# A hybrid encoder layer: tail passes of one and three tiles instead of two and two, and row pairs dealt out anew

## The chip, the cores and the metric

The kernel runs on one core of one Trainium2 chip. The metric is the time of one execution in microseconds (us) on the device; lower is better. Everything is float32 unless said otherwise.

## The reference

One layer of an encoder over 512 tokens of width 1024. After an input LayerNorm it computes

```python
z = h @ w_in + b_in               # Fourier groups | dilated q,k,v | memory q | 3 x 1024 gates
y_a = Re(FFT2(z_fourier)) @ w_a   # 512 -> 1024
y_b = dilated_attention(z) @ w_b  # 256 -> 1024
y_c = memory_attention(z) @ w_c   # 512 -> 1024
merged = sigmoid(g0)*y_a + sigmoid(g1)*y_b + sigmoid(g2)*y_c
h = LN1(ALPHA*h + merged @ w_o)
q = (h @ w_pq)                    # 8 heads x (64 + 64)
s1, s2 = q1 @ sub_keys1.T, q2 @ sub_keys2.T           # 128 keys each
v1, i1 = top_k(s1, 16); v2, i2 = top_k(s2, 16)
sc, ic = top_k(v1[:, None] + v2[None, :], 16)         # of 256 sums
expert = i1[ic // 16] * 128 + i2[ic % 16]             # one of 16384
act = gelu(u_tab[expert] . h)                         # 8 x 16 = 128 experts a token
y = sum(softmax(sc) * act * v_tab[expert])
out = LN2(ALPHA*h + y)
```

`u_tab` and `v_tab` have 16384 rows of 1024 numbers (67 MB each).

## The kernel before

Tokens are held in four tiles of 128 (tile r has tokens r, r+4, ...). Four engines and SyncE, which issues DMAs, run programs of their own, written out by hand, that meet at semaphores. TensorE (PE) writes results into eight banks of PSUM in the order of one list of units; each unit has a reader, ScalarE ("act") or VectorE ("dve"), and a bank is filled again when its reader is done (`Units`, L108; `plan`, L175).

**The tail** follows the attentions. It goes over token tiles in two passes g, `GROUPS` (L50): tiles 0, 1, then tiles 2, 3. A pass has, for each of 8 column blocks j and 3 branches b, a gate unit `G` (8 products with a weight block as the stationary and the tokens of the pass, 256 columns, as the moving operand) and a branch unit `Yo` (4, 2 or 4 products); in order G, G, Yo, Yo (`gate_units`, L128). ScalarE takes G through a sigmoid, VectorE multiplies and adds into `merged` (L1163). Then the output product `WO`, four weight chunks by token tile (L752), which VectorE adds to h; then `first_norm` (L1195), one LayerNorm for each tile; transposes of the new h (`h1T`); and for 8 heads the query product `Q` and the scores `SC` (L764 to L778). `tail_units` (L151) gives the whole order: pass 0 up to WO, the first 8 gate units of pass 1, the queries of pass 0, the other gate units of pass 1, WO of pass 1, queries of pass 1. Each pass loads all its weights anew, by chunks of up to 1 MB, through a ring of four slots, of three from pass 1 on; SyncE asks for a chunk when the slot's last user is complete (`chunk_plan`, L246; `load`, L471). A float32 product appears in the profile as two records, a transpose as one.

**The experts** are found in two ways. Tiles 0 and 1 (`GATHER`) read the 128 rows that each token picked from each table by indirect DMA: a *row pair* p is, on VectorE, the dot of h with a row of `u_tab` (`dot`, L1280) and, 21 steps later (`LAG`), the weighed addition of a row of `v_tab` into `y_acc` (`weigh`, L1298). There are 256 pairs and 277 steps, in order of a step s = 8 x tile + head, 16 pairs each; rows come through two rings of five, issued by GpSimd (POOL). At each pair with p % 16 = 6 VectorE also does the top-16 of step s + 2 (`top_halves`, `top_pairs`, L1200 to L1245), and ScalarE the softmax terms and the gelu of finished steps (`after_pairs`, L939). Tiles 2 and 3 (`DENSE`) go through both tables whole: 128 products S with the u table, of which 64 come first (`table_dots`, L812); one-hot products X (`scatter`, L818) that spread the gates over experts, 32 batches for each half; and 128 sums V with the v table into PSUM (`table_sums`, L830). The order is S(0..63), X of half 0, V and S alternating 64 times (called V0 below), X of half 1, V 64 times (V1), and the last norms.

**Where the pairs go.** VectorE's order is fixed by the counts of L66 to L73: `TAIL_PAIRS` = 32 between the units of pass 1, evenly from its unit 6 on (`tail_pairs`, L88, L1354 to L1359); `TOP_PAIRS` = 16, one after each top-16 of the dense tiles (L1361); 26 in `REST_PAIRS`, after `shares` (L1247), which waits for an exponential that ScalarE runs when it has taken S(47) (`HELD`, L968); 10 in each X phase (`X_PAIRS`); 112 in V0 and 71 in V1 (`V_PAIRS`).

```python
for n, key in enumerate([key for key in dve_tail if key[1] == 1]):
    tail_unit(key)
...
    pairs(tail_pairs(n - 1) if n else 0, tail_pairs(n))
first_norm(1)
```

Of the kernel before, what the change touches and what calls it, by code (L numbers as in the profile page):

```python
# [271 lines left out]
def build(nc, x, mem, rel_bias, ln0_g, ln0_b, w_in, b_in, w_a, w_b, w_c, w_mem_kv, w_o,  # L272
# [10 lines left out]
    with ctx:  # L283
# [320 lines left out]
        def _(pe):  # L604
# [132 lines left out]
            def tail_unit(key):  # L737
                what, g = key[0:2]
                lo = place(g) if what != "ET" else 0
                toks = slice(lo, lo + GW)  # L740
                if what == "G":
                    j, b = key[2:]
                    w = chunk(chunk_of(key))
                    product(key, bank(key, 0, GW), [(w[:, k, (j % 2) * P:(j % 2 + 1) * P], hT[:, k, toks])
                                                    for k in range(DK)])
                elif what == "Yo":
# [704 lines left out]
```

## Time and profile before

| | us |
|---|---|
| median of 3 executions | 1941.82 |
| lowest, highest | 1940.89, 1942.91 |
| the profiled execution itself | 1940.42 |
| its span in the profile | 1938.6 |

```profile
PE 1752.5 (90%) x7748; PEld 1324.9 (68%) x7748; DVE 1273.0 (66%) x2650; ACT 202.5 (10%) x422; POOL 640.3 (33%) x536
## 2 busy tenths in 40 slices
PE   7999999998999699999558899999999867899993
PEld 6588878887888578888457766666666567644441
DVE  3342184113065969994998877767876889876667
...
PEclk9999999999999889999877899999999977899997
DMA  6624201452388957777953399999999942599995
```

Times in the rows are us from the start of the span. The first line is busy time, share of the span and instructions of each engine (PEld is PE's loading of weights, DVE VectorE, ACT ScalarE, POOL GpSimd). Below it the span is cut into 40 slices of 48.5 us; a digit is the busy share of a slice in tenths, PEclk the granted clock of PE in tenths, DMA the mean share of the 16 DMA engines. The tail's first pass lies in slices 6 to 9, its second in slices 9 to 14, S in slices 14 to 19, the X phases in slices 20 to 22 and 32 to 34. In a row, "arena" is the one large array in which almost all tiles lie, so a row is told apart by its line number, shape and time.

### The profile page before, as it was taken

To read this page: it belongs to the slowest core of one execution; us is meant where nothing else is said; L and a number is where in the kernel's file an instruction comes from. 1 tells how busy PE (TensorE), PEld (TensorE's weight loads), DVE (VectorE), ACT (ScalarE), POOL (GpSimd) and SP (SyncE) were. 2 spreads that over 40 slices of the span, in tenths; PEclk is the share of its full clock that TensorE was granted. 3 is DMA by queue.
4 is the path that set the end of the run, shared out by engine and by line. 5 is a ranking of instruction groups with operands and counts; after the bars stand their busy time and mean duration, and the time that the engine had idled before them with its cause. 6 is when DMAs were issued, how large, how long until landed. Compare 5 with 4: busy or idle time off the path is not lost.

```text
span 1938.6 us, 20568 instructions
## 1 busy us (share of the span) xinstructions
PE 1752.5 (90%) x7748; PEld 1324.9 (68%) x7748; DVE 1273.0 (66%) x2650; ACT 202.5 (10%) x422; POOL 640.3 (33%) x536
## 2 busy tenths in 40 slices
PE   7999999998999699999558899999999867899993
PEld 6588878887888578888457766666666567644441
DVE  3342184113065969994998877767876889876667
ACT  1101042000212021111100011101110100000000
POOL 1000000000023512223732377556566622475431
PEclk9999999999999889999877899999999977899997
DMA  6624201452388957777953399999999942599995
GB/s 215 228 66 136 81 2 59 150 170 94 126 264 310 387 193 249 238 253 287 393 179 96 124 402 409 409 409 409 394 409 409 409 152 66 174 410 409 409 406 207
DMA packets 193840, 493.88 MB, mean 255 GB/s; under 512 B 14104, under 2 KB 92953, under 8 KB 193445
## 3 DMA queue, kind: packets, MB, share of 16 engines
q0 software_dynamic: 74672, 271.55, 37.0%
q1 hardware_dynamic: 119068, 221.01, 31.9%
q8 instruction: 62, 1.02, 0.2%
q14 instruction: 38, 0.30, 0.0%
HBM read 489.32 MB, written 7.90 MB: 256 GB/s over the span
## 4 chain that ended last, share of the span: by engine, by line
PE 48%; DMA 19%; DVE 18%; POOL 8%; issue 6%; ACT 0%; SPq 0%; DVEq 0%; ACTq 0%
PE ps L615 47%; DMA arena<-in_v_tab_dram,experts 17%; DVE arena L1308 6%; POOL arena L580 4%; POOL arena L589 4%; DVE arena L1286 3%; DMA arena<-in_w_mem_kv_dram 1%; PE ps L627 1%; DMA arena<-in_u_cols_dram 1%; DVE i L1209 1%; DMA arena<-in_w_in_dram 1%; DVE arena L1275 1%; DVE pos L1224 1%; DVE v L1208 1%; DVE best L1223 1%
## 5 line engine op out<-in xcount | busy, mean ns | idle before, releaser
L615 PE MATMUL ps<-arena 128*128 128x256 f32 (+5 forms) x6272 | 1526.2, 406 | 100.6 <-DVE arena L1276 66.6
L615 PEld LDWEIGHTS ps<-arena 128*128 128x128 f32 (+2 forms) x6272 | 1116.8, 186 | 501.2 <-issue 254.5
L580 POOL DMA_INDIRECT arena<-in_u_tab_dram,experts x256 | 328.0, 1281 | 937.4 <-DVE dots L1286 540.3
L1308 DVE SCALAR_TENSOR_TENSOR arena<-arena,coef 128x1024 f32<-128x1024 f32 x254 | 326.9, 1287 | 95.8 <-DMA arena<-in_v_tab_dram,experts 94.9
L1286 DVE CUSTOM_DVE_ANT_0 arena<-arena 128x1024 f32<-128x1024 f32 x256 | 312.9, 1224 | 82.5 <-DMA arena<-in_u_tab_dram,experts 82.5
L589 POOL DMA_INDIRECT arena<-in_v_tab_dram,experts x256 | 301.1, 1176 | 141.8 <-DVE arena L1308 88.4
L865 ACT ACTIVATE arena<-ps 128x256 f32<-128x256 f32 (+1 forms) x204 | 87.9, 438 | 715.2 <-PE ps L615 660.4
L615 PE MATMUL ps<-hotg,arena 128*128 128x64 bf16 x768 | 99.0, 302 | 29.6 <-DVE hotg L1276 29.6
L615 PEld LDWEIGHTS ps<-hotg,arena 128*128 128x128 bf16 x768 | 91.9, 146 | 33.0 <-DVE hotg L1276 32.3
L1171 DVE TENSOR_TENSOR arena<-arena,ps 128x256 f32<-128x256 f32 x32 | 13.4, 420 | 124.9 <-PE ps L615 124.9
L865 ACT ACTIVATE arena<-ps,bT 128x256 f32<-128x256 f32 (+1 forms) x68 | 36.5, 537 | 350.9 <-PE ps L615 350.9
L1347 DVE TENSOR_TENSOR arena<-ps,arena 128x512 f32<-128x512 f32 x64 | 44.1, 690 | 26.1 <-PE ps L615 26.1
L627 PE MATMUL ps<-ident,arena 128*128 128x128 f32 x208 | 29.9, 297 | 24.0 <-DVE arena L1036 18.0
L615 PE MATMUL ps<-hT_low,w_high 128*128 128x512 f32 x128 | 50.0, 391 | 0.0
L615 PE MATMUL ps<-hT_high,w_high 128*128 128x512 f32 x128 | 49.8, 389 | 0.0
L615 PE MATMUL ps<-hT_high,w_low 128*128 128x512 f32 x128 | 49.8, 389 | 0.0
L573 POOL DMA_DIRECT2D arena<-in_ln_g_dram x1 | 0.5, 547 | 141.5 <-PE ps L615 141.5
L1275 DVE TENSOR_TENSOR arena<-iota_x,keyT 128x1024 bf16<-128x1024 bf16 x64 | 44.3, 692 | 2.2
L627 PEld LDWEIGHTS ps<-ident,arena 128*128 128x128 f32 x208 | 26.2, 154 | 25.5 <-DVE arena L1036 18.8
L1109 DVE CUSTOM_DVE_ANT_0 arena<-ps,arena 128x512 f32<-128x512 f32 (+1 forms) x32 | 16.6, 556 | 39.9 <-PE ps L615 39.8
L937 ACT ACTIVATE act<-dots 128x16 f32<-128x16 f32 x16 | 3.4, 213 | 335.3 <-DVE dots L1286 335.3
L1168 DVE TENSOR_TENSOR arena<-arena,ps 128x256 f32<-128x256 f32 x16 | 6.7, 420 | 44.9 <-PE ps L615 44.4
(129 smaller groups left out, 812.3 us busy)
## 6 DMA issues: line engine op xcount, KB each, us to landing
arena<-in_u_cols_dram SPq DMA_DIRECT2D x128, 512.0 KB, 6.7
arena<-in_v_tab_dram SPq DMA_DIRECT2D x128, 512.0 KB, 6.8
arena<-in_w_in_dram SPq DMA_DIRECT2D x37, 1024.0 KB, 5.4
arena<-in_w_o_dram SPq DMA_DIRECT2D x8, 1024.0 KB, 6.9
arena<-in_w_pq_dram SPq DMA_DIRECT2D x8, 1024.0 KB, 6.4
beta_copies<-beta_rows SPq DMA_DIRECT2D x1, 4608.0 KB
arena<-in_w_mem_kv_dram SPq DMA_DIRECT2D x4, 1024.0 KB, 19.0
arena<-in_w_a_dram SPq DMA_DIRECT2D x8, 512.0 KB, 5.2
```

The source lines that it names most:

```text
L580: nc.gpsimd.indirect_dma_start(out=u_ring[:, n % ROWS, :], out_offset=None, in_=u_tab[0], in_offset=bass.IndirectOffsetOnAxis(ap=experts[: ...
L589: nc.gpsimd.indirect_dma_start(out=v_ring[:, n % ROWS, :], out_offset=None, in_=v_tab[0], in_offset=bass.IndirectOffsetOnAxis(ap=experts[: ...
L615: return nc.tensor.matmul(dst, lhsT, rhs, start=start, stop=stop, skip_group_check=True)
L627: last = nc.tensor.transpose(bank(key, n * P, (n + 1) * P), src, ident[:])
L865: nc.scalar.activation(dst, src, func, **kw).then_inc(done, 1)
L1208: c.link(*[nc.vector.max(v12[:, x, lo:hi], half(src, x)) for x in range(2)])
L1209: c.add(*[nc.vector.max_index(i12[:, x, lo:hi], v12[:, x, lo:hi], half(src, x)) for x in range(2)])
L1223: c.link(nc.vector.max(best[:, s, lo:hi], src))
L1275: nc.vector.tensor_tensor(hot2[:, n % 2], iota_x[:], wide(keyT[:, 1, :], KEYS), ALU.is_equal)
L1286: nc.vector.tensor_tensor_reduce(row, row, h[:, GATHER[s // HEADS], :], 1.0, 0.0, ALU.mult, ALU.add, dots[:, s % 2, k:k + 1]).then_inc(u_u ...
L1308: nc.vector.scalar_tensor_tensor(out=y_acc, in0=row, scalar=by, in1=y_acc, op0=ALU.mult, op1=ALU.add).then_inc(v_used, 1)
L1347: nc.vector.tensor_tensor(mine, bank(key).rearrange("p (e t) -> p e t", t=BT), mine, ALU.mult).then_inc(done, 1)
```

## The change

`GROUPS` becomes tile 0 alone and then tiles 1, 2 and 3: a pass has 128 and then 384 columns. `GATHER` and `DENSE` stay tiles 0, 1 and tiles 2, 3. The second pass has 24 Yo and 12 WO units; its scores are two units a head, one for the dense tiles and one for tile 1; its norm is one call over three tiles. The attended values, `merged`, `sig`, `part`, `qT` and `y_acc` get new places and sizes in the arena (`y_acc` is now the columns of tile 0 in hT), and since the attended values of tiles 1 to 3 lie where the ring of the u table will be, SyncE waits for the last Yo before the first table load. Of the row pairs 56 instead of 32 go to the tail, 8 instead of 16 to the top-16 phase, 4 instead of 10 to each X phase, 118 instead of 112 to V0, and 61 instead of 71 are left for V1.

```diff
--- before.py
+++ after.py
...
-GROUPS = ((0, 1), (2, 3))
-GATHER = GROUPS[0]
-DENSE = GROUPS[1]
+GROUPS = ((0,), (1, 2, 3))
+WIDTHS = tuple(len(tiles) * P for tiles in GROUPS)
...
 LAG = TOPK + 5
 PAIRS_IN = GN * TOPK + LAG
 TOP_AT = 6
-TAIL_PAIRS = 32
-TOP_PAIRS = DN
+TAIL_PAIRS = 56
+TOP_PAIRS = 8
 REST_PAIRS = 26
-X_PAIRS = (10, 10)
-V_PAIRS = (112, PAIRS_IN - TAIL_PAIRS - TOP_PAIRS - REST_PAIRS - sum(X_PAIRS) - 112)
+X_PAIRS = (4, 4)
+V_PAIRS = (118, PAIRS_IN - TAIL_PAIRS - TOP_PAIRS - REST_PAIRS - sum(X_PAIRS) - 118)
 FIRST_TOPS = 6
-TAIL_UNITS = 32
+TAIL_UNITS = 36
 HELD = 48
...
+    return [(("WO", g, c, r), "dve") for c in range(4) for r in range(len(GROUPS[g]))]
+def score_units(g, n):
+    return [(("SC", g, n, part), "act") for part in range(len(score_tiles(g)))]
+def score_tiles(g):
+    return (DENSE, GROUPS[1][0:1]) if g else (GROUPS[0],)
...
-    out = [(("h1T", g, r, q), "act") for r in range(GT) for q in range(2)]
+    out = [(("h1T", tile, q), "act") for tile in GROUPS[g] for q in range(2)]
     for n in range(HEADS):
         out.append((("Q", g, n), "act"))
         if n >= 1:
-            out.append((("SC", g, n - 1), "act"))
-    return out + [(("SC", g, HEADS - 1), "act")]
+            out += score_units(g, n - 1)
+    return out + score_units(g, HEADS - 1)
...
-        o_1 = at(56, 10).rearrange("p (k s) -> p k s", k=10)
-        merged = at(66, 8).rearrange("p (k s) -> p k s", k=DK)
-        sig = at(74, 4).rearrange("p (b s) -> p b s", b=SIGS)
-        part = at(78, 2).rearrange("p (b s) -> p b s", b=2)
-        qT = at(80, 2).rearrange("p (b s) -> p b s", b=2)
+        o_0 = at(56, 5).rearrange("p (k s) -> p k s", k=10)
+        merged = at(66, 12).rearrange("p (k s) -> p k s", k=DK)
+        sig = at(78, 6).rearrange("p (b s) -> p b s", b=SIGS)
+        part = at(84, 3).rearrange("p (b s) -> p b s", b=2)
+        qT = at(61, 3).rearrange("p (b s) -> p b s", b=2)
         scores = [at(170, 16).rearrange("p (s k) -> p s k", s=GN), at(88, 16).rearrange("p (s k) -> p s k", s=DN)]
...
-        y_acc = hT[:, 4:8, 0:GW]
+        y_acc = hT[:, :, 0:P]
...
-        o_0 = at(152, 10).rearrange("p (k s) -> p k s", k=10)
+        o_1 = at(146, 15).rearrange("p (k s) -> p k s", k=10)
...
             for i in range(15, len(chunks)):
                 load(i)
+            wait_full(sp, ("Yo", 1, DK - 1, 2))
...
-                    product(key, bank(key, 0, GW), [(w[:, k, (j % 2) * P:(j % 2 + 1) * P], hT[:, k, toks])
-                                                    for k in range(DK)])
+                    product(key, bank(key, 0, WIDTHS[g]), [(w[:, k, (j % 2) * P:(j % 2 + 1) * P], hT[:, k, tokens(g)])
+                                                           for k in range(DK)])
...
-                    r, q = key[2:]
-                    tile = GROUPS[g][r]
-                    pe.wait_ge(h1_ready, g * GT + r + 1)
+                    tile, q = key[1:]
+                    pe.wait_ge(h1_ready, tile + 1)
...
-                        wait_done(pe, ("h1T", g, GT - 1, 1))
-                    product(key, bank(key, 0, GW), [(w[:, k, (n % 2) * P:(n % 2 + 1) * P], hT[:, k, toks])
-                                                    for k in range(DK)])
+                        wait_done(pe, ("h1T", GROUPS[g][-1], 1))
+                    product(key, bank(key, 0, WIDTHS[g]), [(w[:, k, (n % 2) * P:(n % 2 + 1) * P], hT[:, k, tokens(g)])
+                                                           for k in range(DK)])
...
-                    n = key[2]
+                    n, half = key[2:]
...
-                    for r in range(GT):
-                        last = mm(bank(key, r * 2 * KEYS, (r + 1) * 2 * KEYS), query(g, n)[:, r * P:(r + 1) * P],
+                    for i, tile in enumerate(score_tiles(g)[half]):
+                        r = tile - GROUPS[g][0]
+                        last = mm(bank(key, i * 2 * KEYS, (i + 1) * 2 * KEYS), query(g, n)[:, r * P:(r + 1) * P],
                                   KK[:], True, True)
...
-                    n = key[2]
-                    take(key, scores[g].rearrange("p (r n) k -> p r n k", r=GT)[:, :, n, :],
-                         bank(key).rearrange("p (r k) -> p r k", r=GT))
+                    n, half = key[2:]
+                    if g == 1 and half == 0:
+                        take(key, scores[1].rearrange("p (r n) k -> p r n k", r=GT)[:, :, n, :],
+                             bank(key).rearrange("p (r k) -> p r k", r=GT))
+                    else:
+                        take(key, scores[0][:, g * HEADS + n, :], bank(key, 0, 2 * KEYS))
...
-            top_pairs = lambda e: TAIL_PAIRS + min(TOP_PAIRS, e * 3 // 10)
+            top_pairs = lambda e: TAIL_PAIRS + min(TOP_PAIRS, e * TOP_PAIRS // HELD)
...
                     if b == 0:
-                        nc.vector.tensor_tensor(merged[:, j, :], sig[:, n % SIGS, :], bank(key, 0, GW), ALU.mult
+                        nc.vector.tensor_tensor(into, sig[:, n % SIGS, 0:m], bank(key, 0, m), ALU.mult
                                                 ).then_inc(done, 1)
                     else:
-                        c.link(nc.vector.tensor_tensor(part[:, n % 2, :], sig[:, n % SIGS, :], bank(key, 0, GW),
-                                                       ALU.mult))
+                        c.link(nc.vector.tensor_tensor(gated, sig[:, n % SIGS, 0:m], bank(key, 0, m), ALU.mult))
                         wait_done(dve, ("Yo", g, j, b - 1))
-                        nc.vector.tensor_tensor(merged[:, j, :], merged[:, j, :], part[:, n % 2, :], ALU.add
-                                                ).then_inc(done, 1)
+                        nc.vector.tensor_tensor(into, into, gated, ALU.add).then_inc(done, 1)
...
-                for r, tile in enumerate(GROUPS[g]):
-                    wait_done(dve, ("WO", g, 3, r))
-                    layer_norm(h_tile, [tile], c, gain_in, 64, h1_ready)
+                wait_done(dve, ("WO", g, 3, len(GROUPS[g]) - 1))
+                layer_norm(h_tile, list(GROUPS[g]), c, gain_in, 64, h1_ready)
...
-                g, i = divmod(s, DN)
-                wait_done(dve, ("SC", g, i % HEADS))
+                if s < GN:
+                    wait_done(dve, ("SC", s // HEADS, s % HEADS, s // HEADS))
+                else:
+                    wait_done(dve, ("SC", 1, s % HEADS, 0))
...
-                pairs(TAIL_PAIRS + i, TAIL_PAIRS + i + 1)
+                pairs(TAIL_PAIRS + TOP_PAIRS * i // DN, TAIL_PAIRS + TOP_PAIRS * (i + 1) // DN)
```

## Rows read from the trace of the kernel before

**Rows 1.** The page: moved GB/s in 40 slices, shares of the chain of waits
```profile
GB/s 215 228 66 136 81 2 59 150 170 94 126 264 310 387 193 249 238 253 287 393 179 96 124 402 409 409 409 409 394 409 409 409 152 66 174 410 409 409 406 207
...
PE 48%; DMA 19%; DVE 18%; POOL 8%; issue 6%; ACT 0%; SPq 0%; DVEq 0%; ACTq 0%
```

**Rows 2.** Stretches: length, busy us per engine (records), granted clock, DMA share, GB/s
```profile
323.50:463.20 139.70, 138.64 (x640) 121.54 (x640) 19.78 (x47) 10.42 (x22) 0.00 (x0) 1.00 0.43 136
526.40:626.40 100.00, 99.39 (x460) 86.95 (x458) 56.01 (x151) 20.99 (x36) 29.74 (x27) 1.00 0.82 275
631.40:668.20 36.80, 26.36 (x112) 21.93 (x110) 36.28 (x75) 0.40 (x2) 21.95 (x21) 0.94 1.03 384
668.20:685.00 16.80, 3.96 (x17) 3.19 (x17) 12.76 (x41) 2.39 (x4) 1.88 (x2) 0.50 0.80 302
...
893.20:987.00 93.80, 53.77 (x248) 45.71 (x246) 84.27 (x164) 12.62 (x27) 61.01 (x51) 0.80 0.94 361
1102.60:1553.60 451.00, 440.98 (x1536) 291.97 (x1536) 344.39 (x601) 47.42 (x100) 285.44 (x226) 0.99 1.01 402
1677.80:1907.60 229.80, 225.53 (x512) 93.82 (x512) 157.82 (x211) 3.83 (x8) 123.74 (x113) 1.00 1.01 399
```

**Rows 3.** Timeline of PE, 323 to 500: start, us, operation, records, idle before
```profile
323.53 110.77 PE L615 MATMUL ps<-arena 128*128 128x256 f32 x512 [0.69 <-DVE arena L1135]
...
468.52 21.22 PE L615 MATMUL ps<-arena 128*128 128x256 f32 x88 [5.33 <-DMA arena<-in_w_in_dram]
489.57 1.91 PE L627 MATMUL ps<-ident,arena 128*128 128x128 f32 x16
```

**Rows 4.** Timeline of DVE, 604 to 676
```profile
636.36 0.48 DVE L1208 MAX8 v<-arena 128x8 f32<-128x128 f32 x2
...
644.67 0.41 DVE L1180 SCALAR_TENSOR_TENSOR arena<-arena,ps 128x256 f32<-128x256 f32 x1
645.00 1.22 DVE L1286 CUSTOM_DVE_ANT_0 arena<-arena 128x1024 f32<-128x1024 f32 x1
...
646.14 1.28 DVE L1308 SCALAR_TENSOR_TENSOR arena<-arena,coef 128x1024 f32<-128x1024 f32 x1
647.34 0.41 DVE L1180 SCALAR_TENSOR_TENSOR arena<-arena,ps 128x256 f32<-128x256 f32 x1
...
668.23 1.27 DVE L1016 BATCH_NORM_STATS2 stats<-arena 128x6 f32<-128x512 f32 x2
...
669.78 0.15 DVE L1021 TENSOR_SCALAR rs<-moments 128x1 f32<-128x1 f32 x1
...
672.65 1.28 DVE L1033 SCALAR_TENSOR_TENSOR arena<-arena,moments 128x1024 f32<-128x1024 f32 x1
```

**Rows 5.** Timeline of PE's weight loads, 245 to 252
```profile
245.13 1.86 PEld L615 LDWEIGHTS ps<-arena 128*128 128x128 f32 x16 [1.03 <-issue]
```

**Rows 6.** DMA issues, KB each and us to landing, 330 to 430, then 631 to 668
```profile
arena<-in_w_in_dram SPq DMA_DIRECT2D x9, 1024.0 KB, 5.3
...
arena<-in_w_pq_dram SPq DMA_DIRECT2D x3, 1024.0 KB, 17.2
```

**Rows 7.** The page: costliest groups, busy us, mean ns of one
```profile
L1347 DVE TENSOR_TENSOR arena<-ps,arena 128x512 f32<-128x512 f32 x64 | 44.1, 690 | 26.1 <-PE ps L615 26.1
```

**Rows 8.** Timeline of DVE, 850 to 990
```profile
892.17 0.42 DVE L1255 TENSOR_REDUCE gate_sum<-gate 128x16 f32<-128x256 f32 x1 [20.36 <-ACT gate L970]
...
911.72 0.23 DVE L1294 SCALAR_TENSOR_TENSOR coef<-gate,gate_inv,act 128x16 f32<-128x16 f32 x1 [5.31 <-ACT act L937]
```

**Rows 9.** Timeline of PE, 980 to 1120
```profile
995.84 3.09 PE L615 MATMUL ps<-hotg,arena 128*128 128x64 bf16 x24
998.75 3.09 PE L615 MATMUL ps<-arena 128*128 128x64 bf16 x24
1003.98 3.12 PE L615 MATMUL ps<-hotg,arena 128*128 128x64 bf16 x24 [2.14 <-DVE hotg L1276]
```

**Rows 10.** Timeline of DVE, 1880 to 1938.6
```profile
1922.15 2.47 DVE L1382 SCALAR_TENSOR_TENSOR arena<-arena,ps 128x1024 f32<-128x1024 f32 x2
```

More of the change, by code:

```diff
@@ L236, in chunk_of @@
     what, g = key[0:2]
+    if what == "h1T":
+        return None
     if what == "G":
@@ L438, in wait_done, with tokens, attended_of @@
             eng.wait_ge(emptied[units.reader[key]], units.ordinal[key])
-        def place(g):
-            return GROUPS[g][0] * P
+        def tokens(g):
+            return slice(GROUPS[g][0] * P, GROUPS[g][0] * P + WIDTHS[g])
+        def attended_of(r):
+            return o[0] if r == 0 else o[1][:, :, (r - 1) * P:r * P]
         def query(g, n):
-            return qT[:, (g * HEADS + n) % 2, :]
+            return qT[:, (g * HEADS + n) % 2, 0:WIDTHS[g]]
         def score_of(s):
@@ L738, in tail_unit @@
                 what, g = key[0:2]
-                lo = place(g) if what != "ET" else 0
-                toks = slice(lo, lo + GW)
                 if what == "G":
@@ L749, in tail_unit @@
                     at_o, n = ((0, 4), (4, 2), (6, 4))[b]
-                    product(key, bank(key, 0, GW), [(w[:, k, (j % 2) * P:(j % 2 + 1) * P], o[g][:, at_o + k, :])
-                                                    for k in range(n)])
+                    product(key, bank(key, 0, WIDTHS[g]), [(w[:, k, (j % 2) * P:(j % 2 + 1) * P], o[g][:, at_o + k, :])
+                                                           for k in range(n)])
                 elif what == "WO":
@@ L911, in tail_unit @@
                     n = 2 * GA[0] + 8 * b + j
-                    take(key, sig[:, at_n % SIGS, :], bank(key, 0, GW), ACT.Sigmoid, bias=bT[:, n:n + 1])
+                    take(key, sig[:, at_n % SIGS, 0:WIDTHS[g]], bank(key, 0, WIDTHS[g]), ACT.Sigmoid, bias=bT[:, n:n + 1])
                 elif what == "h1T":
-                    r, q = key[2:]
-                    tile = GROUPS[g][r]
+                    tile, q = key[1:]
                     take(key, hT[:, 4 * q:4 * q + 4, tile * P:(tile + 1) * P], quads(bank(key)))
@@ L1132, in take_attended @@
                 rows = slice(HD * (hd % 2), HD * (hd % 2) + HD)
-                cols = slice((r % GT) * P, (r % GT + 1) * P)
-                nc.vector.tensor_copy(o[r // GT][rows, 4 + hd // 2, cols], bank(key, 0, P)[rows])
-                nc.vector.tensor_copy(o[r // GT][:, 6 + hd, cols], bank(key, P, 2 * P)).then_inc(done, 1)
+                nc.vector.tensor_copy(attended_of(r)[rows, 4 + hd // 2, :], bank(key, 0, P)[rows])
+                nc.vector.tensor_copy(attended_of(r)[:, 6 + hd, :], bank(key, P, 2 * P)).then_inc(done, 1)
             dve.wait_ge(beta_out, 16)
@@ L1314, in gathered_norm @@
                 dve.wait_ge(v_used, (i + 1) * HEADS * TOPK)
-                quarters = h[:, t, :].rearrange("p (a b) -> p a b", a=4)
-                c.link(nc.vector.scalar_tensor_tensor(out=quarters, in0=quarters, scalar=ALPHA, in1=y_acc,
+                parts_of = h[:, t, :].rearrange("p (a b) -> p a b", a=DK)
+                c.link(nc.vector.scalar_tensor_tensor(out=parts_of, in0=parts_of, scalar=ALPHA, in1=y_acc,
                                                       op0=ALU.mult, op1=ALU.add))
```

22 lines of the change are left out of this document (12 added, 10 removed).

## The prediction

> **What bounds the kernel now.** I read the chain of waits first: PE holds 48% of it, transfers 19%, VectorE (DVE) 18% [rows 1], so no one engine sets the time and the stages must be taken singly. The view by stretches does that [rows 2]. The first tail pass (323.5 to 463.2) is pure PE, 138.6 of 139.7 us, DMA at 0.43, no row pair running. In the second pass (526.4 to 626.4) PE is still full, but DVE has only 56 of 100 us and DMA 0.82: there is room. From 631.4 to 668.2 DVE is full (36.28 of 36.80) and DMA is at 384 GB/s: row pairs, not products, set the end. Then a norm with PE nearly idle, the queries (PE), the first 64 table products. The rest phase is DVE, the one-hot phases DVE and PE by turns, V0 (1102.6 to 1553.6) is transfers at 402 GB/s, V1 (1677.8 to 1907.6) has PE at 225.5 of 229.8 us.
>
> A pair is a dot (645.00 to 646.14, 1.14 us) and a weigh (646.14 to 647.34, 1.20): 2.34 us of DVE, and two rows of 128x1024 f32, 1.049 MB, so 1.049/0.4094 = 2.56 us where DMA is full (the 409 of rows 1 for the long slices). All 277 steps stay; they only change place. The first 21 have no weigh. A top-16 step costs 644.67 - 636.36 = 8.3 us [rows 4].
>
> **Products of the tail (PE).** A 256-column product is two records, 110.77/512 = 0.2163 us each [rows 3]. Tile 0 alone has 128 columns. Nearest row: 16 records of 128 columns start within 1.86 us of weight loads, 0.1165 each; exactly half of 0.2163 would be 0.108. I take 0.113, ends 0.108 and 0.1165 [rows 5]. 384 columns are in no row: 1.5 x 0.2163 = 0.3245, ends 0.320 and 0.330 (three quarters of V1's 225.5/512 = 0.440 for 512 columns [rows 2]).
> - Gates and branch products, tile 0: 24 x 8 + 80 products are 544 records (32 before 323.5, 512 in the row): 544 x 0.1033 = -56.2. Output product: 64 records fewer, -13.8. Weight chunks of 1 MB now have about 6.5 us of lead (products 32 x 0.113 plus two small chunks) against a landing of 5.3 [rows 6]; with some 12 us of lead before it was hidden, now it costs 2 (0 to 8). Together -68.0. The wait of 5.33 for the next pass's first chunk stays [rows 3].
> - Early part of pass 2, 88 records x 0.1082 = +9.5; half of the 16 transposes, -0.9; queries of tile 0, 128 x 0.1033 = -13.2; scores, 16 x 0.2163 = -3.5. Together -8.1.
> - Remaining gates, 456 x 0.1082 = +49.3.
> So the last branch product ends at 626.4 - 68.0 - 8.1 + 49.3 = 599.6.
>
> The Trainium skill ("TensorE: Matmul & The Clock Gate", What overlaps and what doesn't) states that a weight load overlaps a running matmul only when their row groups differ, and its LDWEIGHTS section gives 128 columns 107 ns. By that a narrow record would cost 107 + 107 = 213 ns, an estimate from that page, and the first pass would win nothing. The 16 records at 0.1165 speak against it, so it stays a rival with a small chance.
>
> **Row pairs in the tail (DVE).** Here 56 pairs replace 32. They are dealt 56/29 a unit from unit 6 on, so the first weigh comes at unit 18 of 36; the 96 records behind that unit put it at 599.6 - 31.2 = 568.4. Until then there are only dots, hidden as in the 56-of-100 row. From there DVE has 35 pairs, 81.9 us; top-16 steps at pairs 22, 38 and 54, 25.0; coefficients 0.9; six merges of 384 columns 5.4 (0.55 an operation, between 0.41 for 256 [rows 4] and 0.69 for 512 [rows 7]); 12 output adds of 0.34, 4.1. Sum 117.3, plus 0.6 idle: 686.3. PE needs only 192 x 0.2163 = 41.5 us for its output products and is ahead. These 120 us want 70 rows (36.7 MB) and 7.5 MB of weights, 368 GB/s, against 384 in the full stretch: I add 3 (0 to 15). The norm starts at 689.3 instead of 668.2: **+21.1**. The same count by the old numbers (11 pairs, one top step, 8 adds) gives 36.8 us against the 36.8 of the row.
>
> **Norm and queries.** One norm of three tiles instead of two norms of one: a tile more of statistics (1.5) and scaling (2.6), a chain of small operations less (669.78 to 672.65, 2.9) [rows 4]: **+1.2**. Queries of three tiles 128 x 0.1082 = 13.9 and scores 16 x 0.2163 = 3.5: **+17.4**, all open, as DVE waits for scores and PE does nothing else. The new wait of SP ahead of the table loads is for a product that ended before SP's own loads for the output were released, so nothing queued behind it is late: 0.
>
> **Table products.** Eight pairs fewer here gain nothing: before, DVE already waits 20.36 us for ScalarE's exponential, which comes after the 48th product whatever DVE does [rows 8]; now it waits some 60. The rest phase keeps 26 pairs, two top-16 steps (70 and 86 for 54 and 70). One stall goes: the 5.31 us for an activation that ScalarE ran only after product 53 [rows 8]; pair 63's now runs at product 47. The rows then arrive 1.3 late, so **-4.0** (0 to -5.3).
>
> **One-hot phases.** A pair opens a gap: PE starts at 998.75 and 1003.98, 5.23 us apart, against 2.91 from 995.84 to 998.75 without a pair [rows 9]; 2.32 each, six fewer: **-13.9**, twice.
>
> **V0.** Six more pairs at DMA's pace, 6 x 2.56 = **+15.4** (14 at DVE's 2.34).
>
> **V1.** Ten fewer pairs would be -25.6 by DMA. But PE ends at 1907.6 and the last sums wait for both: today the pairs and their norm come last, 1922.15 [rows 2, 10]. Without them PE is left: 225.5 busy plus 3.4 of its 4.3 us idle, 228.9 after V1's start, against 244.4 today: **-15.5**. Ends: -25.6 if PE too were faster, which its row excludes beyond -19.8 (no stall), and -12.
>
> **Sum.** +21.1 + 1.2 + 17.4 - 4.0 - 13.9 + 15.4 - 13.9 - 15.5 = +7.8. On the profiled execution's own 1940.4 (span 1938.6 and 1.8 around it) that is 1948.2; the median shown is 1.4 higher, so 1949.6.
>
> **Rivals.**
> A. Transfers clog the tail. Gathers and 1 KB-packet weights share DMA, a weight chunk then lands in 17.2 us instead of 5.3 [rows 6], and three slots give some 13 of lead. It decides once gathers run at two rows a pair, unit 18 on, and costs about 4 us for each of three or four chunks: +15, 1964. For it: 384 GB/s in the full stretch. Against it: today that stretch shows DVE with no gap.
> B. The favourable ends meet: narrow records at 0.108, no chunk late (-2.7, -2, -3), V1 -19.8, transfers keeping up in V0 at 14.0: about -12, and a gate pass with fewer gaps, -5: 1932. It is the other side, faster; it decides when unit 18 comes before about 560.
> C. The pairs hide wholly behind products, the change doing all that a wider pass offers: PE's output products would end at 642 and the norm start 47 us earlier, 1902. Against it: DVE's 117 us stand after unit 18, whoever is first.
> D. Narrow records cost as much as wide ones, the weight load being in the open: the 672 of them give back 69.4, 2018. Rows 5 are against it.
>
> **How the numbers follow.** Forecast (own range 1940 to 1957) 55%, A 20%, B 18%, C 5%, D 2%. From no change (within 0.2%, 3.9 us, about what a measurement here can tell) the forecast is only 8 us away, so of its 55 some 17 are same and 38 slower; A and D are slower; of B's 18 some 6 are same and 12 faster; C is faster. That makes slower 60, same 23, faster 17. The range 1931 to 1964 takes in B and A and leaves out C, D and the tails.
>
> **What would show it.** First pass: 512 records in about 58 us. Last branch product near 600, norm start near 689 with DVE full for some 120 us before it. Queries 17 us longer. DVE waiting some 60 us for the exponential. One-hot phases near 101 and 110 us. V1 ended by PE, with the last norm of the gathered tiles done 20 us before. It is wrong if PE waits for weights in the gate passes, if DVE waits for rows for more than 5 us before the norm, or if V1 still ends with the pairs.

## The result and the profile after

The changed kernel takes 1949.92 us (median of 14 executions, 1944.83 to 1955.17) against 1941.82 (1938.98 to 1945.26, 14 executions) for the kernel before: ratio 1.0046, 95% interval 1.0035 to 1.0056, so slower by half a per cent. The execution that was profiled took 1946.74, its span is 1944.9; it lies 3.2 under its median, that of before 1.4. On the spans of the profiled executions alone the change costs 6.3 us.

The page of the changed kernel, lines that answer to [rows 1]:

```profile
GB/s 214 228 66 135 81 2 110 286 133 181 230 297 391 399 141 150 208 217 153 351 368 58 44 327 409 409 408 409 385 409 409 407 349 44 22 377 409 409 388 143
...
PE 57%; DMA 16%; DVE 14%; POOL 7%; issue 5%; ACT 0%; SPq 0%; DVEq 0%
```

Weights of the narrow pass come at 286 GB/s in slice 7 (slices are counted from 0) instead of 150. Two slices near the end of the tail (391, 399) stand where one stood: the pairs that now lie there. The last slices fall to 388 and 143, as V1 no longer ends with transfers. Its stretches, columns as in [rows 2] (tile 0's gates and branches; the remaining gates of pass 2; first weigh to norm; norm and transposes; queries and scores; table products; rest; X0; V0; X1; V1):

```profile
320.90:379.00 58.10, 57.73 (x512) 57.35 (x512) 10.64 (x38) 8.09 (x22) 0.00 (x0) 1.00 0.89 283
449.30:596.50 147.20, 147.20 (x457) 86.45 (x455) 87.29 (x212) 25.38 (x39) 53.69 (x45) 1.00 0.74 252
565.60:686.00 120.40, 74.06 (x288) 55.30 (x287) 115.50 (x227) 9.97 (x15) 75.50 (x68) 0.83 1.00 381
686.00:705.10 19.10, 5.90 (x24) 4.70 (x24) 15.62 (x33) 3.59 (x6) 2.69 (x2) 0.50 0.19 61
705.10:759.10 54.00, 53.96 (x176) 34.62 (x177) 37.83 (x142) 10.21 (x23) 5.39 (x4) 0.96 0.33 115
759.10:928.30 169.20, 168.53 (x781) 148.03 (x781) 103.31 (x365) 23.91 (x58) 14.29 (x12) 1.00 0.58 199
928.30:1021.00 92.70, 54.26 (x252) 46.65 (x250) 85.32 (x167) 12.28 (x25) 60.66 (x51) 0.81 0.95 368
1021.00:1122.50 101.50, 94.19 (x768) 91.59 (x768) 87.94 (x135) 0.00 (x0) 11.33 (x8) 0.92 0.16 49
1122.50:1590.20 467.70, 447.61 (x1536) 295.35 (x1536) 358.89 (x619) 48.74 (x102) 291.41 (x237) 0.98 1.01 400
1590.20:1700.30 110.10, 94.09 (x769) 91.43 (x769) 95.99 (x169) 1.68 (x3) 9.70 (x8) 0.88 0.18 61
1700.30:1928.40 228.10, 224.52 (x512) 94.14 (x512) 137.73 (x171) 0.65 (x3) 100.60 (x93) 1.00 0.93 364
```

The third line is the heart of it: DVE has 115.5 of 120.4 us while PE has 74. Transfers run at 381 GB/s there with a DMA share of 1.00, but VectorE waits only some 2 us for rows, so VectorE's own work fills the stretch; whether the transfers would allow a shorter one, no run separates. Timeline of PE through the tail, answering to [rows 3]:

```profile
320.94 47.64 PE L635 MATMUL ps<-arena 128*128 128x128 f32 x424 [0.69 <-DVE arena L1154]
...
449.32 147.22 PE L635 MATMUL ps<-arena 128*128 128x384 f32 x456
601.03 43.12 PE L635 MATMUL ps<-arena 128*128 128x256 f32 x192 [4.48 <-issue]
697.41 1.97 PE L647 MATMUL ps<-ident,arena 128*128 128x128 f32 x8 [53.26 <-DVE arena L1056]
...
705.14 12.85 PE L635 MATMUL ps<-arena 128*128 128x384 f32 x32 [0.73 <-issue]
```

Narrow records cost 47.64/424 = 0.112 us, wide ones 147.22/456 = 0.323. PE is done with its output products at 644 and then stands 53 us, until VectorE has worked off its pairs and the norm. Timeline of DVE at four places, answering to [rows 4], [rows 8] and [rows 10]:

```profile
565.62 0.55 DVE L1188 TENSOR_TENSOR arena<-arena,ps 128x384 f32<-128x384 f32 x1 [8.69 <-PE ps L635]
...
687.38 2.46 DVE L1036 BATCH_NORM_STATS2 stats<-arena 128x6 f32<-128x512 f32 x4
...
928.30 0.42 DVE L1274 TENSOR_REDUCE gate_sum<-gate 128x16 f32<-128x256 f32 x1 [61.05 <-ACT gate L990]
...
973.39 0.49 DVE L1205 CAST keyT<-ps 128x128 bf16<-128x128 f32 x2 [3.16 <-PE ps L647]
...
1928.46 2.47 DVE L1401 SCALAR_TENSOR_TENSOR arena<-arena,ps 128x1024 f32<-128x1024 f32 x2 [24.87 <-PE ps L635]
```

At 565.62 is the last long wait for PE before the full stretch, at 687.38 the norm begins. At 928.30 VectorE has waited 61 us for the exponential, room that no pair uses; at 1928.46 it has waited 24.9 us for PE, where before it came last.

### The profile page after: what moved, and what is told of

The parts are those of the page before. It is cut to its first block, busy times and chain, and to the rows that moved or that the text cites. A ratio compares the mean times of both kernels' runs of the same rounds, so it can differ in the third digit from the quotient of the medians.

```text
span 1944.9 us, 20553 instructions
## 1 busy us (share of the span) xinstructions
PE 1755.8 (90%) x7748; PEld 1274.2 (66%) x7748; DVE 1269.6 (65%) x2620; ACT 204.8 (11%) x431; POOL 619.9 (32%) x536
## 3 DMA queue, kind: packets, MB, share of 16 engines
q8 instruction: 62, 1.02, 0.2%
## 4 chain that ended last, share of the span: by engine, by line
PE 57%; DMA 16%; DVE 14%; POOL 7%; issue 5%; ACT 0%; SPq 0%; DVEq 0%
PE ps L635 56%; DMA arena<-in_v_tab_dram,experts 11%; DVE arena L1327 5%; POOL arena L600 3%; POOL arena L609 3%; DMA arena<-in_v_tab_dram 2%; DVE arena L1305 2%; DMA arena<-in_w_mem_kv_dram 1%; PE ps L647 1%; DVE i L1228 1%; DMA arena<-in_w_in_dram 1%; DMA arena<-in_u_tab_dram,experts 1%; DVE pos L1243 1%; DVE v L1227 1%; DVE best L1242 1%
## 5 line engine op out<-in xcount | busy, mean ns | idle before, releaser
L635 PE MATMUL ps<-arena 128*128 128x256 f32 (+6 forms) x6272 | 1528.8, 406 | 90.0 <-DVE arena L1295 41.9
L635 PEld LDWEIGHTS ps<-arena 128*128 128x128 f32 (+2 forms) x6272 | 1065.3, 186 | 543.0 <-issue 280.3
L600 POOL DMA_INDIRECT arena<-in_u_tab_dram,experts x256 | 317.5, 1240 | 940.3 <-DVE dots L1305 578.6
L609 POOL DMA_INDIRECT arena<-in_v_tab_dram,experts x256 | 291.1, 1137 | 141.1 <-DVE arena L1327 89.0
L883 ACT ACTIVATE arena<-ps 128x256 f32<-128x256 f32 (+2 forms) x212 | 88.8, 427 | 661.1 <-PE ps L635 597.4
L635 PEld LDWEIGHTS ps<-hotg,arena 128*128 128x128 bf16 x768 | 91.3, 146 | 24.5 <-DVE hotg L1295 23.1
L1191 DVE TENSOR_TENSOR arena<-arena,ps 128x128 f32<-128x128 f32 (+1 forms) x32 | 13.4, 418 | 97.1 <-PE ps L635 85.2
L883 ACT ACTIVATE arena<-ps,bT 128x128 f32<-128x128 f32 (+2 forms) x68 | 36.6, 538 | 313.9 <-PE ps L635 313.8
L1129 DVE CUSTOM_DVE_ANT_0 arena<-ps,arena 128x512 f32<-128x512 f32 (+1 forms) x32 | 16.6, 556 | 39.9 <-PE ps L635 39.8
```

The costliest lines, as they stand in the source:

```text
L600: nc.gpsimd.indirect_dma_start(out=u_ring[:, n % ROWS, :], out_offset=None, in_=u_tab[0], in_offset=bass.IndirectOffsetOnAxis(ap=experts[: ...
L609: nc.gpsimd.indirect_dma_start(out=v_ring[:, n % ROWS, :], out_offset=None, in_=v_tab[0], in_offset=bass.IndirectOffsetOnAxis(ap=experts[: ...
L635: return nc.tensor.matmul(dst, lhsT, rhs, start=start, stop=stop, skip_group_check=True)
L883: nc.scalar.activation(dst, src, func, **kw).then_inc(done, 1)
```

## The experiments

The counts of pairs are given as tail / top-16 / rest / each X / V0 / V1: 32/16/26/10/112/71 before, 56/8/26/4/118/61 in the changed kernel. First a table: the median of each kernel, and from its profiled execution the start of the queries, of the shares (VectorE's first operation after the exponential), of X0, V0, X1, V1, and the last sums.

| kernel | median | queries | shares | X0 | V0 | X1 | V1 | last sums |
|---|---|---|---|---|---|---|---|---|
| before | 1941.82 | 684.97 | 892.17 | 987.1 | 1102.6 | 1553.7 | 1677.8 | 1922.15 |
| changed | 1949.92 | 705.14 | 928.30 | 1021.0 | 1122.5 | 1590.2 | 1700.3 | 1928.46 |
| new passes, old counts | 1934.42 | 667.49 | 889.10 | 981.6 | 1097.1 | 1548.1 | 1672.2 | 1916.15 |
| old passes, new counts | 1980.95 | 750.72 | 958.24 | 1051.2 | 1152.7 | 1624.6 | 1734.6 | 1964.74 |
| 40 in the tail, 24 top-16 | 1931.43 | 683.39 | 912.77 | 1005.1 | 1106.6 | 1574.7 | 1684.8 | 1915.28 |
| 112 in V0 | 1925.14 | 705.91 | 928.72 | 1021.5 | 1123.0 | 1574.8 | 1676.2 | 1908.05 |
| before, ScalarE's formula | 1940.88 | 684.99 | 894.02 | 987.2 | 1102.7 | 1554.2 | 1678.2 | 1922.77 |
| early tail | 1936.43 | 692.73 | 915.32 | 1007.9 | 1109.5 | 1578.6 | 1688.7 | 1916.38 |
| free room | 1868.08 | 680.82 | 909.29 | 988.2 | 1082.8 | 1526.5 | 1617.8 | 1849.40 |
| free room, old passes | 1909.14 | 734.86 | 952.90 | 1031.1 | 1125.7 | 1569.4 | 1660.8 | 1891.57 |
| free room, even tail | 1879.00 | 694.43 | 921.40 | 998.8 | 1093.3 | 1538.5 | 1629.9 | 1860.49 |
| free room, 38 by unit 23 | 1865.45 | 679.96 | 902.59 | 980.4 | 1074.9 | 1518.6 | 1610.0 | 1840.70 |

**1. The two halves of the change, each alone.** The passes without the counts, and the counts without the passes. ScalarE's formula goes with both, and the counts alone also bring the line that deals the pairs of the top-16 phase:

```diff
 # new passes, old counts: the changed kernel with
-TAIL_PAIRS = 56
-TOP_PAIRS = 8
-X_PAIRS = (4, 4)
+TAIL_PAIRS = 32
+TOP_PAIRS = 16
+X_PAIRS = (10, 10)
 # and V_PAIRS from 118 to 112
```

> The passes of one and three tiles with the old counts of row pairs (32 in the tail, 16 at the top-16 steps, 10 in each one-hot phase, 112 in V0, 71 in V1). Theory: the wide pass alone is worth nothing. PE ends its last output product near 643, and with fewer pairs behind it the norm starts near 649 (19 us earlier than before), but the queries of three tiles cost 17 and the norm 1; everything after is as before: 1941. Rival 1, the new passes gain and the new dealing loses it: about 1925. Rival 2, the passes lose and the dealing gives back: 1959 or more.

> The two passes of two tiles with the new counts (56, 8, 4, 118, 61). Theory: 24 more pairs in a tail whose VectorE is full from the first weigh on: from unit 16 (595) it has 35 pairs, three top-16 steps, the merges and adds, 116 us, and DMA adds some 5, so the norm starts near 717 instead of 668, +49; then -4, -14, +15, -14, -16: 1959. Rival, the dealing is neutral by itself because a pair costs the same wherever it is done: 1942.

Measured: passes alone 1934.42 (1933.03 to 1938.29), ratio 0.9965 (0.9949 to 0.9980), so faster by a third of a per cent where no change was expected; counts alone 1980.95 (1979.58 to 1983.02), 1.0196 (1.0179 to 1.0213), slower and 22 more than expected. In spans: the passes are worth -6.0 with the old counts and -36.3 with the new (1981.2 to 1944.9); the counts cost +42.6 on the old passes and +12.3 on the new. So the wide pass makes room for pairs. With the new counts the room was filled with more than it holds.

Both misses have a place. With the passes alone the queries start 17.5 earlier, the shares 3.1, X0 5.4, the last sums 6.0: most of the gain goes back in the longer queries and scores, as expected, but 3.0 less of it than the 17.4 reckoned. The first 32 query records of three tiles took 10.56 us here and 12.85 in the changed kernel. Timeline of PE, new passes with old counts:

```profile
660.09 1.97 PE L647 MATMUL ps<-ident,arena 128*128 128x128 f32 x8 [17.73 <-DVE arena L1056]
662.61 1.97 PE L647 MATMUL ps<-ident,arena 128*128 128x128 f32 x8 [0.55 <-DVE arena L1056]
665.13 1.63 PE L647 MATMUL ps<-ident,arena 128*128 128x128 f32 x8 [0.55 <-DVE arena L1056]
667.49 10.56 PE L635 MATMUL ps<-arena 128*128 128x384 f32 x32 [0.73 <-issue]
```

The granted clock over the first queries was 1.00 here (667.5 to 678) and 0.82 there (705.1 to 718), and the third transpose already runs faster in the one and not in the other. In the kernel before, the first 32 query records of pass 1 took 10.10 us and those of pass 0, at a granted clock of 1.00, 7.14. Timeline of PE, before:

```profile
492.38 7.14 PE L615 MATMUL ps<-arena 128*128 128x256 f32 x32 [0.89 <-issue]
...
684.97 10.10 PE L615 MATMUL ps<-arena 128*128 128x256 f32 x32 [0.73 <-issue]
```

So it too loses 3 us there, and this kernel has them back. The rest of the miss is the rest phase (92.5 us for 94.9). ScalarE's formula, which the expectation had forgotten, is in it; case 3 takes it alone.

With the counts alone, the norm starts at 733.95 where 717 was expected, and V0 is 20.8 longer than before (471.9 us) where 15 was expected. PE waits for weights all through the second pass. Timeline of PE, old passes with new counts:

```profile
607.51 12.48 PE L615 MATMUL ps<-arena 128*128 128x256 f32 x48 [7.58 <-DMA arena<-in_w_in_dram]
625.95 11.76 PE L615 MATMUL ps<-arena 128*128 128x256 f32 x40 [5.97 <-DMA arena<-in_w_in_dram]
641.40 12.31 PE L615 MATMUL ps<-arena 128*128 128x256 f32 x48 [3.69 <-DMA arena<-in_w_in_dram]
659.84 10.15 PE L615 MATMUL ps<-arena 128*128 128x256 f32 x32 [6.12 <-DMA arena<-in_w_o_dram]
```

That is rival A's mechanism, in the kernel that lacks the wide pass. Transfers move 387 GB/s from 600 to 735.

**2. Fewer pairs in the tail, fewer in V0.** The changed kernel with one number moved at a time:

```diff
-TAIL_PAIRS = 56
-TOP_PAIRS = 8
+TAIL_PAIRS = 40
+TOP_PAIRS = 24
 # the other kernel: V_PAIRS from 118 to 112 in V0, 61 to 67 in V1
```

> The changed kernel with 16 pairs moved from the tail (40) to the top-16 phase (24), where VectorE waits 61 us for the exponential. Theory: that wait is free room; the first weigh moves to unit 22 and the norm starts near 662 instead of 687, and nothing later moves: 1926. The wait for the exponential shrinks from 61 to some 15. Rival, the top-16 phase is bound by something else (ScalarE, which takes table products in order behind the pairs' activations, or rows that arrive late): no gain, 1950.

> The changed kernel with 6 pairs moved from V0 (112) to V1 (67). Theory: V1 is ended by PE with some 25 us of room for pairs, which take 4.06 us each beside the v table; V0 shortens by 6 x 2.56 to 2.8 us and V1 stays: 1935. Rival, V1 is bound by transfers, so the pairs only change place: 1950.

Measured: 1931.43 (1928.97 to 1933.57), ratio 0.9939 (0.9922 to 0.9957), and 1925.14 (1924.89 to 1926.33), 0.9911 (0.9894 to 0.9927). Sixteen pairs out of the tail bring the queries 21.7 earlier (25 was reckoned for the norm), but the shares only 15.5. Their rows now move beside the table columns, and PE waits nine times for columns, 6.4 us in all. Up to the shares it is 5.3 against 0.7 in the changed kernel; that is 4.6 of the 6.2 lost, and the rest is open. VectorE's wait for the exponential shrinks from 61 to 23.1, not to 15. The last sums gain 13.2, and the time lies nearer to the theory (1926) than to the rival (1950). Six pairs from V0 to V1 give more than their own cost: 1925 for the 1935 expected. V0 shortens from 467.7 to 451.8, X1 from 110.1 to 101.4, and V1 lengthens only by 3.7: with the shift the top-16 step of pair 214 also leaves X1, where it was in the open, for V1, where it is hidden. Timeline of DVE, 112 in V0:

```profile
1908.05 2.47 DVE L1401 SCALAR_TENSOR_TENSOR arena<-arena,ps 128x1024 f32<-128x1024 f32 x2 [6.82 <-PE ps L635]
```

The wait of 24.87 at this line has shrunk to 6.82, and PE still ends last. So V1 had been left with room for pairs that V0 paid for at DMA's pace.

**3. ScalarE's formula alone**, since case 1 had brought it in with the passes:

```diff
-            top_pairs = lambda e: TAIL_PAIRS + min(TOP_PAIRS, e * 3 // 10)
+            top_pairs = lambda e: TAIL_PAIRS + min(TOP_PAIRS, e * TOP_PAIRS // HELD)
```

> The kernel before with one line changed: ScalarE's schedule of activations goes by e * TOP_PAIRS // HELD in place of e * 3 // 10; no pass and no pair is dealt anew. Theory: the 5.31 us that VectorE waits for an activation of a pair in the kernel before [rows 8] came of that line alone, so this kernel ends about 5 us earlier, at about 1937, and the wait is gone. Rival: the wait only moves to a later activation or to the exponential's wait, and the time stays at 1942.

Measured: 1940.88 (1936.30 to 1941.69), ratio 0.9995 (0.9984 to 1.0005). No change is seen; the interval leaves room for a gain of 3 us, not for the 5 expected. The rival holds. Timeline of DVE, before:

```profile
938.12 0.48 DVE L1187 CAST keyT<-ps 128x128 bf16<-128x128 f32 x2
```

The same with the formula:

```profile
894.02 0.42 DVE L1255 TENSOR_REDUCE gate_sum<-gate 128x16 f32<-128x256 f32 x1 [22.27 <-ACT gate L970]
...
939.01 0.49 DVE L1187 CAST keyT<-ps 128x128 bf16<-128x128 f32 x2 [2.70 <-PE ps L627]
```

The wait of 5.31 [rows 8] is gone, and in its place VectorE waits 2.70 for PE's transposed keys, which had no wait before. The shares come 1.85 later, as PE's products do by some 1.5 (it waits 3.4 instead of 2.3 us for columns), and the waits for rows are 0.7 longer. Together that is the 5.3, and X0 starts at 987.15, within 0.1 of before. Whether the later products follow from the formula or only from the spread between executions is not shown. The 2.70 is the plain part: a stall ahead of a wait for a slower engine is worth only what that wait leaves over.

**4. The same 56 pairs, dealt earlier.**

```diff
 def tail_pairs(n):
-    return max(0, TAIL_PAIRS * (n - FIRST_TOPS) // (TAIL_UNITS - 1 - FIRST_TOPS))
+    if n <= 13:
+        return max(0, 3 * (n - FIRST_TOPS))
+    if n <= 23:
+        return 21 + (42 - 21) * (n - 13) // 10
+    return 42 + (TAIL_PAIRS - 42) * (n - 23) // (TAIL_UNITS - 1 - 23)
```

> The changed kernel with the same 56 tail pairs, but handed out earlier: three per unit from unit 7 to 13, 21 more up to unit 23, the last 14 up to unit 35. Theory: VectorE stands idle ahead of unit 18 in the changed kernel and is full for 115 of 120 us behind it; given the pairs in that idle time, it ends with TensorE's output products at about 650 instead of 687, and the kernel ends about 37 us earlier, near 1913. Rival: the pairs' rows then compete with the weights of the wide pass, TensorE waits for them as in the kernel with old passes and the new dealing, and the gain is eaten: 1935 to 1950.

Measured: 1936.43 (1934.67 to 1941.22), ratio 0.9975 (0.9964 to 0.9986). The queries start 12.4 earlier, not 37, and the time is in the rival's range. VectorE's busy time from 449 to 565 rises from 57.5 to 82.9 us, so 25 us of work did move to the front, but PE pays for it. Timeline of PE, early tail:

```profile
555.12 28.65 PE L639 MATMUL ps<-arena 128*128 128x384 f32 x88 [2.60 <-DMA arena<-in_w_in_dram]
587.28 17.44 PE L639 MATMUL ps<-arena 128*128 128x384 f32 x48 [3.51 <-DMA arena<-in_w_in_dram]
617.95 43.65 PE L639 MATMUL ps<-arena 128*128 128x256 f32 x192 [13.22 <-issue]
```

Two waits for weights (11.8 us in all from 320 on, against 5.9 in the changed kernel), and 13.22 us ahead of the output products where the changed kernel has 4.48. PE ends them at 661.6 instead of 644.2. In these 13 us VectorE runs a top-16 step (608.40 to 616.6) that comes with pair 38, and only behind it the last merge (616.71) that the output products need; from 615 to 620 no byte moves.

**5. Pairs to where the profile shows room:** 54/26/21/0/108/68, the tail dealt early as in 4; then the same counts on the old passes (with ScalarE's formula and the line of the top-16 phase, as in case 1), and on the new ones, both with the tail dealt evenly.

```diff
-TAIL_PAIRS = 56
-TOP_PAIRS = 8
-REST_PAIRS = 26
-X_PAIRS = (4, 4)
+TAIL_PAIRS = 54
+TOP_PAIRS = 26
+REST_PAIRS = 21
+X_PAIRS = (0, 0)
 # and V_PAIRS from 118 to 108
```

> The changed kernel with pairs moved to wherever its profile shows VectorE idle: 54 in the tail and handed out early, 26 in the top-16 phase (where it waits 61 us for the exponential), 21 in the rest, none in the two X phases, 108 beside V0, 68 beside V1. Theory: queries start near 667, the shares near 889, X0 near 955, V0 is bound by TensorE at some 442, and the last sums come near 1818, so the time is about 1836. Rival: where the pairs' rows move to (tail and scores), TensorE waits for weights and table columns, 10 to 20 us more: 1850 to 1860. Second rival: V1 with 68 pairs is bound by VectorE and gives back 10 to 15.

> The kernel before (its passes of two and two tiles) with the counts of the free-room kernel: 54 pairs in the tail (spread as the kernel before spreads them), 26 top-16, 21 rest, none in X, 108 beside V0. It tells whether the wide pass is needed for the best dealing. Theory: the tail of the old passes has no room for 54 pairs, since the transfers fill up as in the kernel with old passes and the new dealing; last h1T near 745, the exponential's wait near 0, X phases 91 to 95, V0 444; about 1868 + 55 for the later queries - 17 for the shorter queries and scores = 1905. Rival: the pairs' place does not matter once X is empty, and it ends near 1868 as with the new passes.

> The free-room kernel with its 54 tail pairs spread evenly over the units as the changed kernel spreads its 56, not early. Handing out early was worth 12.4 us at the queries with 56 pairs. Theory: queries some 12 us later than in the free-room kernel, since the tail is bound by VectorE behind unit 18, and part of it kept to the end: 1868 + 12 = 1880. Rival: the weights arrive sooner without the early rows and TensorE's waits on in_w_in and on in_w_o (22 us there) shrink, so that no more than 5 us are lost: 1870 to 1873.

Measured: 1868.08 (1867.63 to 1869.42), ratio 0.9623 (0.9603 to 0.9643); on the old passes 1909.14 (1905.80 to 1910.14), 0.9823 (0.9807 to 0.9839); evenly dealt 1879.00 (1877.60 to 1882.94), 0.9678 (0.9662 to 0.9694). The first beats the kernel before by 3.8% and the changed one by 4.2%, but it lies 32 us above its expectation of 1836, and outside its first rival (1850 to 1860); the second is no part of it, as V1 (231.6 us) is ended by PE, on which the last sums wait 4.6 us. The other two came near their expectations of 1905 and 1880. Stretches of it (table products; rest; X0; V0; X1; V1):

```profile
750.00:909.30 159.30, 154.66 (x709) 133.67 (x708) 146.76 (x454) 21.80 (x53) 48.12 (x42) 1.00 0.80 288
909.30:988.00 78.70, 54.68 (x252) 46.56 (x250) 64.40 (x117) 10.59 (x22) 46.11 (x37) 0.89 0.91 346
...
988.17:1082.76 94.59, 93.61 (x769) 91.46 (x769) 81.23 (x126) 0.00 (x0) 5.50 (x6) 0.98 0.12 42
1082.76:1526.48 443.72, 443.72 (x1560) 294.77 (x1561) 334.07 (x589) 47.36 (x100) 268.36 (x216) 1.00 1.01 400
1526.48:1617.79 91.31, 90.53 (x746) 88.29 (x744) 78.95 (x123) 0.00 (x0) 0.00 (x0) 1.00 0.05 18
1617.79:1849.37 231.58, 225.84 (x512) 94.48 (x512) 160.50 (x223) 2.33 (x6) 118.57 (x105) 1.00 0.98 385
```

V0 (443.7) came as reckoned and is now PE from end to end; the X phases are PE's too, at 93.6 of 94.6 and 90.5 of 91.3, with no pair in them. All that lies before is late: the queries by 14 (680.82 for 667), the shares by 6 more (909.29 for 889), X0 by another 13 (988 for 955). In the rest phase VectorE waits 12.85 us for the transposed keys behind PE's table products. These in turn waited 7.4 us for columns. Without that wait the rest phase would be 65.9 us long, the 66 expected.

On the old passes the kernel is 31.0 us longer than on the new ones with the same even dealing (spans 1908.0 and 1877.0), again with PE waiting for weights (22.6 us for w_in and 8.2 for w_o, against 5.9 and 0.8): the wide pass is worth five times what it is worth with the old counts. Early dealing is worth 11.1, near the 12 expected. The expectation of the even tail names 22 us of PE's waits for w_in and w_o in the free-room kernel; its trace has 10.2 (9.4 and 0.8).

**6. The last merge ahead of the top-16 step.** The free-room kernel, with 38 in place of 42 pairs by unit 23:

```diff
-        return 21 + (42 - 21) * (n - 13) // 10
-    return 42 + (TAIL_PAIRS - 42) * (n - 23) // (TAIL_UNITS - 1 - 23)
+        return 21 + (38 - 21) * (n - 13) // 10
+    return 38 + (TAIL_PAIRS - 38) * (n - 23) // (TAIL_UNITS - 1 - 23)
```

> The free-room kernel with 38 instead of 42 of its 54 tail pairs dealt by unit 23, the rest over the output units. In the free-room kernel (and in the one with the early tail alone) TensorE stands for 13.2 us before its output products with no transfer running, since the last merge of the branches is queued on VectorE behind pair 38 and the 8.3 us top-16 step that comes with it. With 38 pairs, pair 38 comes behind that merge. Theory: the 13.2 us shrink to 4.5 as in the changed kernel, and the norm starts 6 to 8 us earlier, then bound by VectorE: 1868 - 7 = 1861. Rival: VectorE or the transfers are full behind the last branch product in any order, the step is only moved, and the time stays at 1867 to 1869.

Measured: 1865.45 (1858.98 to 1869.55), ratio 0.9609 (0.9594 to 0.9623); its interval overlaps that of the free-room kernel (0.9603 to 0.9643), and 1861 was expected. Timeline of PE and of DVE:

```profile
604.68 43.36 PE L639 MATMUL ps<-arena 128*128 128x256 f32 x192 [4.48 <-issue]
...
663.02 2.46 DVE L1040 BATCH_NORM_STATS2 stats<-arena 128x6 f32<-128x512 f32 x4
```

The 13.2 us did shrink to 4.5, and the norm starts at 663.02, in the free-room kernel at 663.05: the rival. PE's output products start 12 us earlier, and PE then stands 25.00 us ahead of the transposes instead of 13.22: VectorE has four pairs more and the step behind the merge. The profiled execution is 8.7 us shorter in span, but that comes later (PE waits 2.5 us for columns instead of 7.4, and X0 follows), and the spread of 10 us over the executions says that it is not to be counted on.

## Why the prediction was right, step by step

The time came as forecast, 1949.9 for 1949.6, and the terms came within 2 us, all but the rest phase by the mechanism named. The agreement to a few tenths is luck. Misses of the terms in part cancel (the norm starts 1.9 earlier than forecast, the rest phase gives 1.8 less), and on the profiled executions 1948.2 was forecast and 1946.7 measured; the median then lies 3.2 above its profiled execution, where 1.4 was taken. The terms, relative to before:

| step | forecast | measured |
|---|---|---|
| last branch product ends | 599.6 | 596.5 |
| start of the norm | 689.3, +21.1 | 687.4, +19.2 |
| norm and transposes | +1.2 | +1.0 |
| queries and scores | +17.4 | +16.4 |
| table products | 0 | -0.5 |
| rest | -4.0 | -2.2 |
| X0, X1 | -13.9 each | -14.0 each |
| V0 | +15.4 | +16.6 |
| V1 and the last sums | -15.5 | -16.2 |
| sum | +7.8 | +6.3 |

**Tail products.** A record was taken at 0.113 and 0.3245 us and measured at 0.112 and 0.323. Rival D falls: in the narrow pass PEld is busy 57.35 us for 512 loads and PE 57.73 for 512 records, in the same 58.10 us, so load and product run beside each other. The row of before had already shown it: 138.64 us of products and 121.54 of loads in 139.70 [rows 2]. By the rule of the Trainium skill ("TensorE: Matmul & The Clock Gate", What overlaps and what doesn't) that the prediction weighed, they would have stood one behind the other, each record taking the whole array (128*128 in the rows); the measurement decides against it for these float32 products. The 1 MB chunks came in time, with 0.30 us waited instead of the 2 taken. (Rival D's 2018 is 1948.2 + 69.4, on the profiled execution; on the median it is 2019.)

**Pairs in the tail.** Unit 18, behind which the first weigh stands, came at 565.6 for 568.4, and VectorE was full, 115.5 of 120.4 us, as reckoned. The waits for rows ahead of the norm are some 2 us, under the 5 named as the sign of failure. Rival A did not occur here: in the gate passes PE waits 0.30 us for a weight chunk beside the 5.59 for the next pass's first one, which the kernel before has too (5.33). Case 1 shows it where the pass is narrower. Cases 4 and 5 show it in small (11.8 and 9.4 us of waits for w_in instead of 5.9), and case 2 with table columns. Rival B did not come either: unit 18 was not there before 560, and V0 was dearer than taken. Rival C's 642 for the end of PE's output products was right (644); that the norm could not follow them was right too.

**Queries.** Reckoned at full clock. Both kernels lose 2 to 3 us to a low granted clock at the first 32 records (12.85 for 10.56, 10.10 for 7.14), so that it nearly cancels in the difference, and what is left, 0.7, is most of the 1.0 by which the term was too large; where it is granted in full, as in case 1, the step costs 2.3 less.

**Rest, the step that missed.** "One stall goes: the 5.31 us" was the term -4.0; measured is -2.2. The stall did go, but in its place stands a wait for transposed keys (3.16 at 973.39), which the prediction had put at nothing: 5.3 less 3.2 is 2.1. The 1.3 that the term took for later rows did not show (waits for rows 2.6 us in this phase, before 2.7). VectorE is held behind PE's table products twice in this phase: at its start by the exponential after product 48, and later by the keys behind the last products. Case 3 has the same: with the stall removed alone, the rest phase is 1.8 shorter, the shares come 1.85 later, and the kernel's time is not seen to move.

**X phases.** 2.32 us a pair held from ten to four pairs (14.0/6 = 2.33). Below that it is less: from four to none X0 goes from 101.5 to 94.6, 1.7 each, until PE is the bound.

**V0 and V1.** V0 went by transfers as taken (DMA share 1.01, 400 GB/s), but at 2.77 us a pair for 2.56; between 112 and 118 pairs in case 2 it is 15.9/6 = 2.65. V1 is PE's: 228.1 for 228.9. (The prediction's bound without a stall, -19.8, is a slip: 244.4 less 225.5 is 18.9. Nothing else but rival B's "about -12" rests on it.) The gathered norm is done 25 us before PE's end, where 20 was reckoned. This is where the change loses: six pairs were added where each costs its full time, and ten were taken from V1, where the last six of them gained 3.7 in all. Case 2 puts these six back: -20.4 at the last sums, of which 8.7 is X1's, as a top-16 step leaves it. The kernel before had such a step in X1 too (124.1 us for 115.5 of X0), so that part is a gain beyond the change's own loss; some 12 is what the six pairs cost.

## What to carry to other kernels

Work dealt out by counts belongs where the engine that sets the stage leaves it room; take for each stage the busy time of all engines and of the transfers, put no more filler into a stage than it holds before the filler itself sets its length, and look last for waits that a dealing has left unused, as those of 25 and 61 us here. A change of structure (here the wide pass) must be judged with the dealing that it is for: the same edit was worth 6 us with one and 31 and 36 with two others. Remove a stall only after asking what the next wait on the same engine hangs on.

## What the runs showed of the hardware

- A float32 record of 128 columns with a new weight block each time costs 0.112 us, of 256 columns 0.2163, of 384 0.323, all at a granted clock of 1.00: in proportion to the columns, plus a few ns. At 128 columns the weight load (57.35 us busy for 512) still hides beside the products (57.73).
- The first 32 wide query records, behind a stand of PE and 24 transposes, take 10.56 us in some kernels and 12.5 to 12.85 in others, at mean granted clocks of 1.00 and 0.82 to 0.84. The clock stands at 0.50, the lower of its two levels (1.2 and 2.4 GHz), over the norm ahead of them (686.0 to 705.1 in the changed kernel), and eight transposes take 1.97 us there and 1.04 to 1.09 where it is granted in full; the kernels differ in when it rises. The length of the stand doesn't sort them: 17.7, 25.0, 32.5 and 41.9 us of idle PE gave 10.56, and 13.2, 23.4 and 53.3 gave 12.51, 12.69 and 12.85. What does was not settled; 2 us of such a stage can't be forecast from these traces.
- Gathers of 4 KB rows together with weights of 1 KB packets reach a mean of 381 to 387 GB/s over stretches of 120 and 135 us with a DMA share of 1.00 and 1.02, below the 409 of the table phases; single slices of 2 us in the early tail reach 405 to 415. With the counts alone of case 1, PE feels it more than VectorE does: it waits up to 7.58 us for a weight chunk, while VectorE waits at most 1.20 for a row (555 to 735). From 600 to 690 its w_in chunks of 1 MB land in 23.6 us (median), against 5.3 in the first pass of the kernel before, and a gathered row for each partition in 9.0 to 9.2.
